# A third tile's key search moved from the projection stage to the attention stage, its mask by way of memory, and sinks exponentiated in two instructions a tile

## What was changed

`LATE_TILES` has three tiles, 29, 30 and 31, so VectorE's searches of the first stage end with tile 27. The mask of a late tile is stored to memory when its close is done, and loaded from there like those of the other tiles; the next late row is loaded behind that store, at tiles 16 and 24 (before: at tile 19). The sinks of one job of heads A (4 of 8 heads) are exponentiated in one instruction, from a difference that VectorE makes with one instruction more; before, each head had its own instruction. All lists of turns are written anew. The code that finds the place of a tile in ScalarE's order (`n_act`) is left out below, as are the lists of turns.

```diff
-SEARCHED = TILES - 2
+SEARCHED = TILES - 3
 LATE_TILES = tuple(range(SEARCHED, TILES))
...
+ACT_TILES = (2, 4, 6, 8, 10, 12, 14, 16, 18, 20, 22, 24, 26, 28)
...
             def searches():
-                for a in range(2, SEARCHED, 2):
+                for a in ACT_TILES:
                     yield from search(a)
...
             def searches():
-                for a in range(3, SEARCHED, 2):
-                    yield from search(a)
+                for a in range(2, SEARCHED):
+                    if a not in ACT_TILES:
+                        yield from search(a)
...
         pieces = [("exp", n, a_place(g, h)) for g in range(2) for h in range(2)]
-        return [x for p in pieces for x in (p, ("sink", n, p[2]))]
+        return pieces[0:2] + [("sink", n, 0)] + pieces[2:4]
...
-LATE_LOADS = (19,)
+LATE_STORED = (16, 24, 30)
...
                 if t in LATE_TILES:
-                    sp.wait_ge(s_lmask, LATE_TILES.index(t) + 1)
-                    sp.dma_start(mask[t % 2][:, 0:near], late_mask[:, 0:near]).then_inc(s_m[t % 2], 16)
-                    sp.dma_start(mask[t % 2][:, near:near + NEAR], late_mask[:, near:near + NEAR]).then_inc(s_m[t % 2], 16)
+                    sp.wait_ge(s_lstore, 16 * (LATE_TILES.index(t) + 1))
+                    sp.dma_start(mask[t % 2][:, 0:near], chosen[t, :, 0:near]).then_inc(s_m[t % 2], 16)
+                    sp.dma_start(mask[t % 2][:, near:near + NEAR], chosen[t, :, near:near + NEAR]).then_inc(s_m[t % 2], 16)
                     return
...
+            def store_late(i):
+                a = LATE_TILES[i]
+                sp.wait_ge(s_lmask, i + 1)
+                sp.dma_start(chosen[a, :, 0:(a + 1) * P], late_mask[:, 0:(a + 1) * P]).then_inc(s_lstore, 16)
+
             def load_late(i):
-                if i:
-                    sp.wait_ge(s_lmask, i)
                 width = (LATE_TILES[i] + 1) * P
                 sp.dma_start(late_row[:, 0:width], late[i, :, 0:width]).then_inc(s_lrow, 16)
...
-                if t in LATE_LOADS:
-                    load_late(LATE_LOADS.index(t) + 1)
+                if t in LATE_STORED:
+                    i = LATE_STORED.index(t)
+                    store_late(i)
+                    if i + 1 < len(LATE_STORED):
+                        load_late(i + 1)
...
                 if kind == "sink":
-                    h = a_head(k, i)
-                    act.activation(lsink[:, h:h + 1], sink[:, h:h + 1], ACT.Exp, bias=top_a[:, k, i:i + 1]).then_inc(s_sink, 1)
+                    act.activation(lsink[:, :].rearrange("p (v g) -> p v g", v=KVH)[:, :, 2 * k:2 * k + 2],
+                                   sink_d[:, k, :].rearrange("p (v g) -> p v g", v=KVH), ACT.Exp).then_inc(s_sink, 1)
                     return
...
+                    tick(dve.tensor_tensor(sink_d[:, k, :].rearrange("p (v g) -> p v g", v=KVH),
+                                           sink[:, :].rearrange("p (v g) -> p v g", v=KVH)[:, :, 2 * k:2 * k + 2],
+                                           part_a[:, :].rearrange("p (v g) -> p v g", v=KVH), ALU.subtract))
+                    dve.wait_ge(s_dve, tick.n)
                     dve.tensor_scalar(top_a[:, k, :], part_a[:, :], -1.0, None, ALU.mult).then_inc(s_top, 1)
...
                         if i:
-                            dve.wait_ge(s_m[LATE_TILES[i - 1] % 2], 32 * (LATE_TILES[i - 1] // 2))
+                            dve.wait_ge(s_lstore, 16 * i)
```

More of the change, by code:

```diff
@@ L205 @@
[L205 to L209, removed]
@@ new lines @@
+t j2 t2 j2 u5 j u4 t2 u t j u4 t2 j u3 j t2 j u4 t2 u2 t j u j t j t j2 t2 j2 u5 j u4 t u2 t2 u j u3 t2 j u3 j u2 t2
+j u j u7 t2 j t2 j t j2 t2 j2 u9 j u4 t2 u2 t j u4 t2 j u3 j u2 t2 j u j u7 t2 j t2 j t j2 t2 j2 u9 j u4 t3 j u5 t2 j
+u3 j u t2 j u3 j u4 j u4 t3 j u3 t2 j2 t2 j2 u13 j u4 t3 j u4 t u2 t j u2 j u t2 j u3 j u4 j u7 t3 j t2 j2 t2 j2 u13
+j u4 t2 u t j u3 t u2 t j u2 j t2 j u4 j u8 j u7 t3 j t2 j2 t2 j2 u17 j u4 t2 u t j u3 t2 j u j u2 t2 j u j u4 j u8 j
+u4 t2 j u3 t2 j t j2 t2 j u2 j u2 j u13 j u4 t2 j u3 t2 j u3 t j u2 j u2 t2 j u2 j u4 j u8 j u4 t2 j u3 t2 j u t j u2
@@ L213 @@
+j u3 t2 j u j u3 j u11 j u4 t2 j u3 t2 j t j u j u3 t2 j u j u4 j u12 j u4 t2 j u3 t2 j t j u2 j u2 t2 j u2 j u3 j
+u12 j u4 t u2 t2 u j t j t j2 t2 j2 u4 j u21 j2 t u4 t u3 t2 j u3 t j u2 j u3 t2 j u2 j u3 j u12 j u7 t2 j t2 j t j2
+t2 j2 u2 j u23 j2 t u8 t2 u j u3 j u3 t2 j2 u4 t j u5 t j u4 t u4
 """)
 ACT_TURNS = in_turn("""
-b36 r3 b r b5 s4 b2 s2 b2 s b2 s3 b3 r3 s r s2 b3 s3 b2 s3 b2 s b2 s4 r2 b3 r2 s r s2 b3 r3 s4 b2 s2 b2 s b2 s3 r3 s
-b3 r2 s r s b3 r2 s3 b2 s b2 s b2 s3 r3 s b r b2 r s2 r s b3 r2 s2 b2 s2 b2 s b2 s3 r3 s b3 s3 b3 s4 b2 s2 b2 r2 s r
@@ L233 @@
-r3 s r4 b4 r4 b2 r5 b2 r3 b2 r2 b r b r3 b2 r2 b r2 b r4 b2 r2 b r b r7
+b36 r3 b r b2 s2 b3 s2 b2 s2 b2 s b2 s3 b3 r3 s r s2 b3 s3 b2 s3 b2 s b2 s4 r2 b3 r2 s r s2 b r b2 r2 s4 b2 s2 b2 s
+b2 s7 b4 r3 b2 r s2 b2 r3 s b2 r s b2 s3 r3 s b3 r2 s r s b r b2 r s3 b2 s2 b2 s b2 s3 r3 s b3 s3 b3 s4 b2 s2 b2 r2 s
+r s2 b2 s2 r s r s b2 r3 s b4 r3 s2 b2 r2 s r s b2 r s b2 r s3 r s b3 r3 s2 b s b2 s3 b2 s2 b2 s3 b s6 r2 s r s r2 s
+b3 r s r s r2 s2 r b4 r3 b2 s r s b2 r2 s r s b2 r s3 b3 r s r2 s b r2 b s r s3 b2 s3 b3 s3 b2 s b2 s4 b s2 r s r s r
@@ new lines @@
+s r2 s b3 r2 s r2 s2 r2 b2 r b2 r s b2 r2 s b2 r2 s r s b2 r2 s2 b s r s r s b3 r2 s r s r3 s b3 s3 b3 s2 b2 s2 b2 s3
+b s4 r s r2 s r2 s r s r2 s r2 s b3 r3 s4 r2 b4 r2 s b2 r2 s b2 r2 s r b2 r s r s2 b s r2 s b3 r2 s r s r3 s b3 s2 b3
+s2 b2 s2 b2 s3 b s3 r s r s r2 s r2 s r s r3 s b3 r2 s r s3 b4 r3 b2 r s b r s b r3 s b2 r s2 b s r s r2 s r2 s r2 s
+b3 r2 s r2 s3 b4 r3 b2 s2 b2 s2 b2 s2 b s3 r s r2 s r2 s r2 s r2 s r2 s r2 s b3 r2 s r2 s3 b4 r3 s b2 r b r2 s b r2 s
+b2 r s2 b r s r2 s r s r2 s r2 s b3 r3 s3 r3 s b4 s b2 s b2 s2 b2 s2 b s3 r2 s r2 s r2 s r2 s r3 s r2 s b3 r2 s r2 s2
@@ new lines @@
+r b4 r2 s b2 r b r2 s b r2 s b2 s2 b r2 s r2 s r2 s r2 s r2 s r2 s b3 r2 s r2 s2 r3 s b4 s b2 s b2 s2 b2 s2 b s2 r s
+r2 s r2 s r2 s r3 s r3 s r s r3 s b3 r2 s r2 s2 r b4 r2 s b2 r b s b r s b2 r2 s b s r s r b r s r2 s r2 s r2 s r2 s
+r3 s b4 r3 s3 b3 r3 s2 b s b2 s2 b4 s2 b r2 s b r2 s2 r s r2 s r3 s r s r3 s r s r3 s b4 r3 s3 b3 r3 s b s b2 r3 s b2
+r2 s b2 r2 s2 b r2 s b r2 s r2 s r2 s r2 s r2 s r3 s b4 r3 s4 b3 r3 s b3 s r s b2 r2 b2 r2 s r s b s r s b r3 s r3 s
+r2 s r2 s r2 s r3 s b4 r3 s3 b3 r3 s b s b2 s b2 r s b2 r3 s b s r s b r2 s r2 s r3 s r2 s r3 s r2 s r2 s b4 r3 s r s
@@ L234 @@
+b3 r3 s2 b3 s b2 r2 s b2 r2 s b s r2 s b r3 s r2 s r3 s r2 s r2 s r3 s b4 r3 s r s r2 b2 r b s2 b3 s2 b4 s2 b s r b r
+s r2 s2 r s r2 s r3 s r2 s r2 s r3 s r2 s r6 b4 r4 s3 b2 r3 b2 r s r2 b4 r2 s b2 r3 s b s r2 s b r3 s r2 s r3 s r2 s
+r3 s r2 s b4 r3 s r s r3 s b3 s b3 s b2 s b2 s2 b s b s r2 s r3 s r2 s r3 s r2 s r3 s r2 s r3 s r2 s r3 b4 r4 b2 r5
+b2 r3 b2 r3 b r b r3 b2 r2 b r2 b r5 b2 r b r b r6
 """)
 POOL_TURNS = in_turn("""
-n7 a5 n2 a4 n a n a5 n a4 n a6 n a3 n a6 n a3 n2 a4 n a4 n a5 n a9 n2 a15 n a5 n a6 n2 a18 n a3 n a9 n2 a19 n a4 n
@@ L238 @@
-a11 n2 a20 n a5 n a13 n2 a24 n a4 n a14 n a3 n a21 n a5 n a17 n a4 n a23 n a2 n a21 n a4 n a22 n a4 n a24 n a5 n a24
-n a4 n a28 n a3 n a23 n a4 n a32 n a3 n a27 n a4 n a37 n a25
+n7 a5 n2 a4 n a n a6 n a3 n a2 n a5 n a8 n a3 n2 a3 n a9 n a5 n a5 n2 a16 n a3 n a7 n2 a17 n a4 n a9 n2 a21 n a4 n a9
+n2 a19 n a4 n a15 n2 a24 n a3 n a15 n2 a24 n a2 n a20 n2 a27 n a2 n a21 n a4 n a24 n a4 n a22 n a6 n a23 n a4 n a25 n
+a4 n a25 n a4 n a35 n a2 n a25 n2 a41 n a25
 """)
 DVE_TURNS = in_turn("""
-w26 h q w8 h q h q h q s4 h s4 q s19 h c q s11 h s q s16 h s3 q s9 c h s q s3 h s10 q s8 h s7 c s6 q s8 h s6 q s14 h
@@ L244 @@
-c s6 q s7 h s8 q s11 h s2 c s6 q s6 h s8 q s9 h s c s10 q s6 h s9 q s7 h c s12 q s5 h s10 q s7 c h s12 q s5 h s11 q
-s2 c h s14 q s2 h s13 q s4 c h s13 q s5 h s13 q c s h s14 q s5 h s11 c q s4 h s13 q s6 h s11 c q s4 h s15 q s4 h s11
-c q s3 h s20
+w26 h q w8 h q h q h q s4 h s5 q s18 h c q s7 h q s12 h s3 q s13 c h s6 q s7 h s3 q s14 h s5 c s5 q s6 h s6 q s16 h s
+c s5 q s6 h s8 q s10 h s3 c s7 q s8 h s7 q s9 h s2 c s8 q s5 h s11 q s7 h s c s10 q s5 h s10 q s8 h c s10 q s2 h s12
+q s7 h c s11 q s3 h s13 q s5 c h s13 q s5 h s12 q s c s h s13 q s5 h s13 q c h s13 q s8 h s10 c q s4 h s12 q s7 h s c
@@ L247 @@
+q h
 """)
+ACT_TILES = (2, 4, 6, 8, 10, 12, 14, 16, 18, 20, 22, 24, 26, 28)
 PE_TURNS_2 = in_turn("""
[L251 to L254, removed]
@@ new lines @@
+v u t2 v u v t2 u2 t2 v t2 v2 t2 u2 v t3 v t2 u2 t2 v2 t u v u t2 u2 t2 v t2 v2 t2 u2 v u t u2 t3 v t2 v u t2 v2 t2
+u2 t2 v2 u t2 u2 t2 v2 t2 u2 t2 v2 t u2 t2 u t v t v t u t2 v u t2 v t2 v u t2 v u2 t2 v2 t2 u2 t2 v u2 t2 v t2 v t2
+v u2 t2 v u v t u t2 u t2 v2 t3 v t2 v t2 v2 u4 t u t3 v t2 v u2 t2 v2 t2 u2 t2 v u v t2 u t2 v u t2 v t2 v t2 v u2
+t2 v u2 t v t u t2 v t u2 t2 v2 t2 u2 t2 v2 t u2 v t2 u2 t2 v u t2 v t2 v t2 v2 t2 u2 t2 v u2 t2 v2 t2 u2 t2 v u2 t2
```

(82 more changed lines are left out.)

156 lines of the change are left out of this document (33 added, 123 removed).

## The program it belongs to

```python
def sink_attention(q, k, v, bias, mask, sink):              # heads A, window of 128 keys and the own chunk
    s = q·k * (HEAD_DIM ** -0.5) + bias, masked with -inf
    m = maximum(max(s), sink)
    p = exp(s - m)
    w = p / (sum(p) + exp(sink - m))
    return w·v

def dsa_attend(q, qi, wi, k_all, v_all, ki_all, t_pos, topk, rel_bias):   # heads B
    r = relu(qi·ki_all)                                     # 4 indexer heads
    score = sum over heads of r * wi, admissible chunks only
    _, idx = top_k(score, topk)                             # 256 keys for each query
    s = q·k_all[idx] * (HEAD_DIM ** -0.5) + bias[idx]
    return softmax(s)·v_all[idx]

p = rms_norm(x) @ w_in       # 1024 -> 2884: q, k, v, gate of both head groups, indexer q, k, weights
y = x + concat(A * silu(gate_A), B * silu(gate_B)) @ w_out
```

## Baseline

| what | before |
|---|---|
| median of 3 runs | 4820.87 us (4818.37 to 4822.24) |
| the profiled execution, its own time | 4828.94 us |
| span of the profiled execution | 4827.1 us |
| mean granted clock of TensorE | 0.927 |
| TensorE matmuls, busy | 4227.3 us (88%) |
| VectorE, busy | 3476.3 us (72%) |
| ScalarE, busy | 3431.0 us (71%) |
| GpSimd, busy | 1611.6 us (33%) |

### Profiler output for the unedited kernel

How to read it: one execution, slowest core, us unless ns; L and a number is a source line. 1 busy time by engine, 2 the same in 40 slices (tenths; PEclk the granted TensorE clock), 3 DMA queues, 4 the chain that set the end, 5 groups by cost and what they waited for, 6 DMA issues and landing times. The chain is left out here.

```text
span 4827.1 us, 79007 instructions
## 1 busy us (share of the span) xinstructions
PE 4227.3 (88%) x26505; PEld 2711.7 (56%) x26505; DVE 3476.3 (72%) x6644; ACT 3431.0 (71%) x6887; POOL 1611.6 (33%) x1358
## 2 busy tenths in 40 slices
...
GB/s 152 76 74 35 50 38 36 43 32 43 43 46 41 40 42 37 39 54 126 77 59 55 54 30 42 61 40 28 42 29 37 31 25 26 10 173 133 96 105 96
...
## 3 DMA queue, kind: packets, MB, share of 16 engines
...
## 5 line engine op out<-in xcount | busy, mean ns | idle before, releaser
L710 PE MATMUL bank<-w,x 128*128 128x512 f32 (+1 forms) x2848 | 1220.0, 585 | 69.8 <-ACT ring L811 56.3
L1150 DVE TENSOR_SCALAR_CACHE_REDUCE ties<-score,cand 128x512 int8<-128x512 f32 (+13 forms) x448 | 1110.6, 2479 | 83.6 <-POOL score L1027 67.8
L710 PEld LDWEIGHTS bank<-w,x 128*128 128x128 f32 x2848 | 552.8, 198 | 644.7 <-issue 524.5
L915 ACT ACTIVATE act_junk<-score,a_cand,a_sign 128x384 int8<-128x384 f32 (+13 forms) x420 | 879.5, 2094 | 14.0
L1633 POOL TENSOR_TENSOR near_bias<-table,mask 128x2048 f32<-128x2048 f32 (+1 forms) x32 | 130.7, 4084 | 1713.8 <-DVE part L1937 1698.6
L1937 DVE CUSTOM_DVE_ANT_0 row<-bank,mask 128x512 f32<-128x512 f32 (+3 forms) x1024 | 621.4, 636 | 105.3 <-PE bank L1666 103.2
L2041 DVE COPY pT<-bank 128x512 f32<-128x512 f32 (+2 forms) x704 | 425.2, 604 | 339.4 <-PE bank L1682 333.3
L1766 ACT ACTIVATE row<-row,top 128x1024 f32<-128x1024 f32 (+7 forms) x640 | 632.5, 991 | 47.8 <-DVE top L1953 47.4
L1682 PE MATMUL bank<-ident,row 128*128 128x128 f32 x4224 | 602.8, 282 | 27.3 <-DVE pT L2041 17.9
L726 PE MATMUL bank<-kiT,qi 128*128 128x512 f32 (+3 forms) x1136 | 404.8, 493 | 234.6 <-ACT relu L846 234.2
L1858 ACT ACTIVATE pT<-bank 128x512 f32<-128x512 f32 (+2 forms) x704 | 365.3, 519 | 320.2 <-PE bank L1682 234.8
...
## 6 DMA issues: line engine op xcount, KB each, us to landing
...
```

The source lines that it names most:

```text
L710: ins = pe.matmul(p_bank[n % 2][:, 0:n1 - n0], held[:, c * P:(c + 1) * P], w[:, c, n0:n1], start=(c == 0), stop=(c == KC - 1))
L915: tick(act.activation(junk, row, ACT.Sign, bias=c, scale=back, accum_out=a_sum[:, :]))
L1150: n = tick(dve.tensor_scalar(ties[:, 0:width], row, c.bitcast(F32), 0.0, ALU.is_ge, ALU.add, accum_out=counts[:, i:i + 1]))
```

## Expected

VectorE's search of tile 29 was taken to bound the projection stage's end, TensorE the attention stage. 40 us less, 4 and 10 more, 3 less made about 29 us off, 4,792 us; expected 4,790 us, range 4,768 to 4,814.

## Timing with the edit

The kernel now needs 0.54% less time.

| | before | after |
|---|---|---|
| median of 4 runs | 4821.56 us (4818.37 to 4829.56) | 4797.39 us (4795.64 to 4797.85) |
| the profiled execution, its own time (span) | 4828.94 us (4827.1) | 4797.85 us (4796.1) |
| VectorE busy, ScalarE busy | 3476.3, 3431.0 us | 3341.7, 3569.9 us |
| attention stage begins (first load of its constants) | 2243.24 us | 2189.85 us |
| last stage begins | 4227.41 us | 4195.75 us |

The ratio is 0.9946, 95% interval 0.9932 to 0.9959. The two traces differ by 31 us and the medians by 24, since the profiled execution of before lies 7 us above the median; a term read from these two traces is uncertain by as much. In the traces the projection stage ends 53.4 us earlier, the attention stage takes 21.7 us longer, and the last stage is the same within 0.7 us: a large gain, two fifths of which is given back one stage later.

What follows compares the result with a forecast made beforehand.

Steps and rivals of the forecast that it cites:

- The main cause: End of the projection stage: VectorE's search of tile 29 runs alone there; moving it ends the stage about 40 us earlier.
- The tail: Projection stage's end: some 48 us with only VectorE busy, of which about 40 us was to be gained.
- a store that it had hidden: Projection stage's end: storing the last row of scores, hidden by VectorE's work so far, keeps 8 us.
- The third search on ScalarE: Attention stage: about 200 us of added ScalarE work fits its free time, costing TensorE 2 to 5 us.
- The third close: Attention stage: closing the third late tile on VectorE slows TensorE and costs 10 us.
- The sinks: Attention stage: 256 ScalarE instructions become 64, with one small VectorE step more a job, gaining perhaps 3 us in short first tiles.
- The strongest way to a slower kernel: Attention stage: no slack on ScalarE and VectorE holds TensorE up 5% over 1,000 us, 50 us; slower given 0.06.

## Review

### Why the prediction was right, and which of its terms were off

The time was forecast 31 us lower, 4,790 us; it came out 24 us lower, 4,797 us, inside the range of 4,768 to 4,814 us. The path was right: a tail of VectorE goes, and a late close takes part of it back. That the size came so close is in part luck, as two of its terms were too small with opposite signs.

**The main cause held.** In its last 48 us, from 2,191 to 2,239 us, the projection stage waited for VectorE alone, which was finishing the search of tile 29. With that search left out of the kernel before, and nothing else done to its order of work, the kernel took 4779.5 us, 44 us less (ratio 0.9908, 0.9893 to 0.9922), and the next stage began 48.0 us earlier. This is the gain; the rest of the change takes part of it back.

**The tail was sized too small.** The forecast took 48 us for the tail and 8 us off for a store that it had hidden, 40 us. The store is there, 6.8 us from its issue to the next stage. But VectorE's tail had a store of its own behind it, 4.4 us from its issue to the next stage, and the last scores also came sooner: GpSimd was done at 2,190.7 us before, at 2,188.2 us with the search gone, at 2,182.9 us with the new lists of turns too. By the traces the attention stage began 53 us earlier in the changed kernel. The medians say less: leaving the search out brought 44 us, where the two traces differ by 50, so some 6 us of the 13 us that the forecast missed may belong to the one execution that was traced of the kernel before, 7 us above its median.

**The third search on ScalarE costs nothing that the runs resolve; 2 to 5 us were forecast.** It was sized rightly, 200 us forecast and 199 us by the traces. The trace before had shown TensorE at 99.3 to 99.6 of 100 us with ScalarE at 62 as at 99. With the middle search's counting passes left out of the changed kernel, 158 us of ScalarE's work in seven tiles, the time was 4796.3 us (4795.6 to 4799.4) against 4797.4, and TensorE took 437.3 us for those tiles against 437.4.

**The third close costs 11 us; 10 were forecast.** With this close left out too the kernel took 4785.4 us, 11 us less, and the tile in which it falls 87.5 us instead of 98.1. It is none of ScalarE's or TensorE's work, yet on the path: it holds VectorE for 8.43 us in one scan, VectorE's copies free TensorE's banks, and TensorE was idle 6.6 us behind that scan and 9.5 us behind VectorE's copies in all. The granted clock of that tile was 0.95 with the close and 1.00 without. That the scan's length, and not the close's 30 us of VectorE's work, sets the cost is read from this trace; no run split the scan. The Trainium skill, "Vector Engine (DVE) Microarchitecture Reference", section "5.2 Measured stream behaviour on trn2", gives built-in operations of one or two sources 1.04 ns a column and some 75 ns an instruction. The trace of the counting pass on VectorE agrees within 4%: 4.21 us over 3,840 columns, where these figures give 4.07 us as an estimate. The scan took twice as long a column, 8.43 us over 3,968 columns or 2.1 ns each.

**The sinks gain nothing in the old order; 3 us were forecast.** With them alone changed the kernel before took 4827.8 us against 4824.2, ratio 1.0009 (1.0000 to 1.0019), and TensorE's weight loads waited 18.0 us for ScalarE's copies against 18.7: ScalarE had the room. In the changed kernel they do matter. With the sinks put back as four instructions in a row it took 4810.8 us, 13 us more, and the same wait was 35.7 us instead of 19.9. The two results differ in how the sinks stand, in the order of turns around them and in the number of late searches, and no run tells which of these makes the 13 us.

**A term was missing.** The forecast priced the attention stage at 11 us more (4 for the search, 10 for the close, 3 less for the sinks) and put the rewritten order of turns at nothing; by the traces the stage took 21.7 us more. Of these 11 are the close. With the third late tile taken out again the stage still took 1991.4 us against 1984.2, 7 us more. The remaining 3 us lie in the first six tiles, where the kernel without the passes did the same work 3 us sooner; the stage of the kernels with the old order of turns came out at 1982.3, 1984.2 and 1985.1 us, so runs differ by about that much. What causes the 7 us stays open: in that kernel the order of turns, the masks by way of memory, the sinks and the choice of late tiles (29 and 31 in place of 30 and 31) all differ from before, and of these a run of its own clears only the sinks (1985.1 us). The traces narrow it: for the same 19,304 matmuls of the stage TensorE was busy 1895.3 us there, against 1889.5 to 1890.3 us in the three kernels with the old order, and idle 96.1 against 94.5 us before, so most of the 7 us are busy time of the same matmuls and not waits; why they take longer is not shown. By the traces, then, the forecast came out close because a gain taken 13 us too small met a price taken 11 us too small.

**The strongest way to a slower kernel did not happen.** It held that three searches and closes would use up ScalarE's and VectorE's slack and cost 50 us. ScalarE went to 98% in the searches with TensorE still at 99%; what reached TensorE was the close on VectorE, with 11 us, and not the search.
